# A mixer and 32-expert decoder layer on one core: expert stage without a pipeline over experts, gather through transposes, late loads issued by SyncE

### What is the reference?

```python
h = x
h = h + mixer(rmsnorm(h, norm_mix), w_in, ...) # attention, gated recurrence and pooling heads, then @ w_out
h = h + moe(rmsnorm(h, norm_moe), w_router, b_router, w1, b1, w2, b2)
return rmsnorm(h, norm_final)

def moe(h, ...):                               # T = 256 tokens, TOP_K = 4, N_EXPERTS = 32
    logits = xt @ w_router + b_router
    top_val, top_idx = lax.top_k(logits, TOP_K)
    gate = jax.nn.softmax(top_val, axis=-1)
    ...                                        # rows sorted by expert
    def expert_block(args):
        xb, e = args
        hh = xb @ w1[e] + b1[e]                # 1024 -> 2048
        glu = jnp.minimum(hh[:, 0::2], SWIGLU_LIMIT)
        lin = jnp.clip(hh[:, 1::2], -SWIGLU_LIMIT, SWIGLU_LIMIT)
        act = glu * jax.nn.sigmoid(SWIGLU_ALPHA * glu) * (lin + 1.0)
        return act @ w2[e] + b2[e]             # 1024 -> 1024
    ...                                        # gated sum over each token's four experts
```

### What does the change do?

On TensorE each item is now up(i), gather(i+1), combine(i-1), the transposes, down(i). The gather multiplies the one-hot matrix by whole rows (4 matmuls instead of 16 pairs over 8 chunks); ScalarE copies the rows, four transposes turn them round, and VectorE applies the gain. All eight chunks of expert 0 go to the ring and three of expert 1 to spare places; the refills after expert 0 are issued chunk by chunk. `w_out` lies in other slots of the `w2` ring, so that the first half of `w2[1]` can be loaded after `mix_part`. In the loop the transfers of w2(i) now stand ahead of those of w1(i), and at the end w1(31) is followed by w2(31) in four quarters. The five late loads move from ScalarE to SyncE, behind `w_out`; the load of the last gain moves behind ScalarE's loop.

```diff
@@ early places
-EARLY = 4
+EARLY = 3
+WOUT_SLOT = {6: 0, 7: 1, 0: 2, 1: 3, 4: 4, 5: 5, 2: 6, 3: 7}
@@ SyncE, mixer
             for n in range(4):
-                sp.dma_start(w2_ring[:, 1, 2 * n:2 * n + 2, :], w_out_v[:, 2 * n:2 * n + 2, :]).then_inc(wout_in[n], 16)
+                slot = WOUT_SLOT[2 * n]
+                sp.dma_start(w2_ring[:, 1, slot:slot + 2, :], w_out_v[:, 2 * n:2 * n + 2, :]).then_inc(wout_in[n], 16)
+            sp.dma_start(row_gain, norm_moe[0].rearrange("(a p j) -> p a j", p=P, j=2)
+                          ).then_inc(late_in, 16)
+            sp.dma_start(wr_sb[:, :, :], w_router[0].rearrange("(k p) e -> p k e", p=P)).then_inc(late_in, 16)
+            sp.dma_start(br_sb[:, :], b_router[0].partition_broadcast(P)).then_inc(late_in, 16)
+            sp.dma_start(moe_gain, norm_moe[0].rearrange("(k p) -> p k", p=P), allow_slow_non_contiguous=True
+                          ).then_inc(late_in, 16)
+            sp.dma_start(b2_sb[:, :], b2[0]).then_inc(late_in, 16)
...
-                        sp.dma_start(w1_early[n], w1_v[0, :, n // 2, n % 2, :]).then_inc(early_in[n], 16)
+                        sp.dma_start(w1_early[n], w1_v[1, :, n // 2, n % 2, :]).then_inc(early_in[n], 16)
                 sp.wait_ge(proj_done, 4 + k)
-                sp.dma_start(w1_ring[:, k, :], w1_v[1 if k < EARLY else 0, :, k // 2, k % 2, :]
-                             ).then_inc(w1_in[k // 2], 16)
-            sp.wait_ge(pv_mm, FOX_H)
-            sp.dma_start(w1_early[2], w1_v[0, :, 1, 0, :]).then_inc(early_in[2], 16)
+                sp.dma_start(w1_ring[:, k, :], w1_v[0, :, k // 2, k % 2, :]).then_inc(first_in[k], 16)
+            sp.dma_start(w1_early[2], w1_v[1, :, 1, 0, :]).then_inc(early_in[2], 16)
...
-            sp.wait_ge(mix_mm, 3)
             for g in range(2):
+                if g == 0:
+                    sp.wait_ge(mix_part, 1)
+                else:
+                    sp.wait_ge(mix_mm, 3)
                 sp.dma_start(w2_slots(1, g), w2_half[1, :, g, :]).then_inc(w2_in[1][g], 16)
-            sp.wait_ge(logit_mm, TC)
-            sp.dma_start(w1_early[3], w1_v[0, :, 1, 1, :]).then_inc(early_in[3], 16)
@@ SyncE, first refills, loop and last loads
-            for a in range(EARLY // 2, KC // 2):
-                sp.wait_ge(w1_used, 2 * a - EARLY + 2)
-                sp.dma_start(w1_slots(a), w1_pair[1, :, a, :]).then_inc(w1_in[a], 16)
+            for n, k in enumerate((4, 5)):
+                sp.wait_ge(w1_used, n + 1)
+                load_chunk(1, k, w1_in[2])
+            sp.wait_ge(w1_used, 4)
+            load_pair(1, 3)
+            sp.wait_ge(w1_used, 6)
+            load_chunk(1, 3, early_in[3])
+            load_chunk(2, 2, w1_in[1])
+            sp.wait_ge(w1_used, KC)
+            load_pair(2, 0)
+            for g in range(2):
+                sp.wait_ge(w2_used, g + 1)
+                sp.dma_start(w2_slots(0, g), w2_half[2, :, g, :]).then_inc(w2_in[0][g], 16)
+            for a in (2, 3):
+                sp.wait_ge(w1_used, KC + 2 * a - 2)
+                load_pair(2, a)
+            sp.wait_ge(w1_used, KC + 5)
+            load_chunk(2, 3, w1_in[1])
+            for g in range(2):
+                sp.wait_ge(w2_used, g + 3)
+                sp.dma_start(w2_slots(1, g), w2_half[3, :, g, :]).then_inc(w2_in[1][g], 16)
...
-            with sp.Fori(1, pairs) as j:
+            with sp.Fori(2, pairs - 1) as j:
                 i = j * 2
+                load_w1(i - 1)
+                load_w2(i, 0)
                 load_w1(i)
-                load_w2(i, 0)
-                load_w1(i + 1)
                 load_w2(i + 1, 1)
+            load_w1(n - 3)
+            load_w2(n - 2, 0)
+            load_w1(n - 2)
+            load_w1(n - 1)
+            e = (n - 1) % E
+            for q in range(4):
+                sp.wait_ge(w2_used, 2 * (n - 3) + q // 2 + 1)
+                sp.dma_start(w2_ring[:, 1, 2 * q:2 * q + 2, :].rearrange("p k n -> p (k n)"),
+                             w2_quarter[bass.ds(e, 1), :, q // 2, q % 2, :].rearrange("e p n -> (e p) n")).then_inc(last_in[q], 16)
@@ ScalarE, mixer
                 if s in SLOT_HEAD:
                     head_exp(SLOT_HEAD[s])
-                if s == 5:
-                    act.dma_start(row_gain, norm_moe[0].rearrange("(a p j) -> p a j", p=P, j=2)
-                                  ).then_inc(late_in, 16)
-                    act.dma_start(wr_sb[:, :, :], w_router[0].rearrange("(k p) e -> p k e", p=P)).then_inc(late_in, 16)
-                    act.dma_start(br_sb[:, :], b_router[0].partition_broadcast(P)).then_inc(late_in, 16)
-                    act.dma_start(moe_gain, norm_moe[0].rearrange("(k p) -> p k", p=P), allow_slow_non_contiguous=True
-                                  ).then_inc(late_in, 16)
-                    act.dma_start(b2_sb[:, :], b2[0]).then_inc(late_in, 16)
@@ ScalarE, one item
+            def item(i):
+                sigmoid(i)
+                rows_taken(i + 1)
+                act_transposed(i)
+                put_transposed(i)
+                y_copy(i)
@@ TensorE, gather
-                gather_chunks(b, range(KC), 0).then_inc(gather_mm, 1)
+                for c in range(TC):
+                    for g in range(2):
+                        last = pe.matmul(psum[g * SLOTS:(g + 1) * SLOTS, 0, :], pick[:, b, c, :],
+                                         xn[:, c, g * 512:(g + 1) * 512], start=c == 0, stop=c == TC - 1)
+                last.then_inc(gather_mm, 1)
+
+            def transpose_rows(i):
+                pe.wait_ge(xg_ready, i)
+                for j in range(4):
+                    last = pe.transpose(psum[:, 0, j * P:(j + 1) * P], xg[:, j * P:(j + 1) * P], ident[:, :])
+                last.then_inc(gatherT_mm, 1)
@@ TensorE, one item
-            def item(i, b, loaded):
-                gather(i, b)
-                transpose_act(i - 1, 1 - b)
-                up(i, b)
-                down(i - 1, 1 - b, loaded)
-                combine(i - 1)
+            def item(i, b, loaded, bias=False):
+                up(i, b)
+                gather(i + 1, 1 - b)
+                if bias:
+                    gated_bias(i - 1)
+                combine(i - 1, start=not bias)
+                transpose_act(i)
+                transpose_rows(i + 1)
+                transpose_put(i, b)
+                down(i, b, loaded)
@@ TensorE, last item
-            transpose_act(n - 2, 0)
-            down(n - 2, 0, 8 * n)
-            up(n - 1, 1)
-            combine(n - 2, second=3)
-            transpose_act(n - 1, 1, free=1)
-            down(n - 1, 1, 8 * n)
+            item(n - 2, 0, 8 * n)
+            up(n - 1, 1)
+            combine(n - 2)
+            transpose_act(n - 1)
+            transpose_put(n - 1, 1)
+            pe.wait_ge(actT_ready, n)
+            for k in range(KC):
+                if k % 2 == 0:
+                    pe.wait_ge(last_in[k // 2], 16)
+                down_chunk(k, 1)
```

More of the change, by code:

```diff
@@ L163, in build @@
         fox_o = xflat[:, 768:1792].rearrange("p (g n) -> p g n", g=2)
-        fox_sq = (gfT.rearrange("p a t -> p (a t)"), hT[:, 0:2, :].rearrange("p a t -> p (a t)"))
+        fox_sq = gfT.rearrange("p a t -> p (a t)")
         oT = {0: q_even[:, 0:2, :], 2: puT, 4: k_even[:, 0:2, :], 6: gqT}
-        h1T = take(KC, T, start=0)
-        xe = take(KC, SLOTS)
+        xe = take(KC, SLOTS, start=2 * D)
         put = take(2, TC, P)
@@ L172, in build @@
         comb = take(TC, P)
+        h1T = arena[:, at[0]:at[0] + KC * T].rearrange("p (k t) -> p k t", k=KC)
         glu = take(512)
@@ L232, in build @@
         w1_in = [sem(f"w1_in{a}") for a in range(KC // 2)]
-        early_in = [sem(f"early_in{k}") for k in range(EARLY)]
+        first_in = [sem(f"first_in{k}") for k in range(KC)]
+        early_in = [sem(f"early_in{k}") for k in range(EARLY + 1)]
+        last_in = [sem(f"last_in{q}") for q in range(4)]
         w2_in = [[sem(f"w2_in{b}_{g}") for g in range(2)] for b in range(2)]
@@ L636, in _ @@
             act.wait_ge(fox_div, 2)
-            act.activation(fox_sq[1], fox_o[:, 1, :], ACT.Square).then_inc(fox_sqd, 1)
+            act.activation(fox_sq, fox_o[:, 1, :], ACT.Square).then_inc(fox_sqd, 1)
             act.wait_ge(hgT_mm, 1)
@@ L671, in _, with rows_taken, act_transposed, put_transposed @@
                 act.activation(expo[:, c, :], logit[:, c, :], ACT.Exp, bias=negtop[:, c:c + 1]).then_inc(gate_exp, 1)
-            def transposed(i):
+            def rows_taken(i):
+                act.wait_ge(gather_mm, i + 1)
+                act.activation(xg, psum[:, 0, :], ACT.Copy).then_inc(xg_ready, 1)
+            def act_transposed(i):
                 act.wait_ge(actT_mm, i + 1)
-                act.activation(actT, psum[:, 1, :].rearrange("p (j s) -> p j s", j=4), ACT.Copy).then_inc(actT_ready, 1)
+                act.activation(actT, psum[:, 3, :].rearrange("p (j s) -> p j s", j=4), ACT.Copy).then_inc(actT_ready, 1)
+            def put_transposed(i):
```

(191 more changed lines are left out.)

13 lines of the change are left out of this document (10 added, 3 removed).

### What did one profiled run look like?

How to read it: one execution, slowest core, us unless ns; L and a number is a source line. 1 busy time by engine, 2 the same in 40 slices (tenths; PEclk the granted TensorE clock), 3 DMA queues, 4 the chain that set the end, 5 groups by cost and what they waited for, 6 DMA issues and landing times.

```text
span 1117.9 us, 13681 instructions
## 1 busy us (share of the span) xinstructions
PE 1045.1 (93%) x5479; PEld 499.1 (45%) x5479; DVE 313.0 (28%) x611; ACT 132.4 (12%) x249; POOL 45.4 (4%) x102
## 2 busy tenths in 40 slices
PE   6789999999999999999999999999999999999996
PEld 5678855344444444444444444444444433333532
DVE  3566333222222222222222222222222222212123
ACT  5422321000000000000000000000000000000002
POOL 6204000000000000000000000000000000000000
PEclk9989999999999999999999999999999999999998
DMA  9932458599999999999999999999999999999991
GB/s 285 365 86 98 174 203 357 243 422 425 427 429 430 428 427 430 428 427 430 429 427 430 427 429 429 427 429 429 427 429 429 428 429 429 429 429 428 427 423 42
DMA packets 48437, 422.46 MB, mean 378 GB/s; under 512 B 10018, under 2 KB 21282, under 8 KB 22978
## 3 DMA queue, kind: packets, MB, share of 16 engines
q1 hardware_dynamic: 41760, 421.28, 90.5%
q10 hardware_dynamic: 6658, 0.92, 0.6%
HBM read 421.14 MB, written 1.05 MB: 378 GB/s over the span
## 4 chain that ended last, share of the span: by engine, by line
PE 56%; DMA 39%; ACTq 2%; ACT 1%; DVE 1%; issue 1%; POOL 0%; SPq 0%; DVEq 0%; POOLq 0%
DMA w_ring<-in_w_dram 39%; PE psum L1406 24%; PE psum L1436 9%; PE psum L1175 6%; PE psum L1375 5%; PE psum L1297 2%; PE psum L1453 2%; PE psum L1197 1%; ACT arena L685 1%; PE psum L1400 1%; ACTq L616 1%; PE psum L1391 1%; ACTq L613 1%; PE psum L1219 0%; PE psum L1160 0%
## 5 line engine op out<-in xcount | busy, mean ns | idle before, releaser
L1406 PE MATMUL psum<-w_ring,arena 128*64 128x512 f32 x2016 | 443.6, 595 | 15.1 <-DMA w_ring<-in_w_dram 15.1
L1406 PEld LDWEIGHTS psum<-w_ring,arena 128*64 128x64 f32 x2016 | 140.9, 137 | 298.9 <-issue 257.7
L1436 PE MATMUL psum<-w_ring,arena 128*64 128x512 f32 x1024 | 225.3, 592 | 1.3 <-ACT arena L675 1.3
L1034 DVE TENSOR_SCALAR arena<-psum 128x512 f32<-128x512 f32 x32 | 22.1, 692 | 474.7 <-PE psum L1406 474.7
L1436 PEld LDWEIGHTS psum<-w_ring,arena 128*64 128x64 f32 x1024 | 72.7, 137 | 147.0 <-issue 145.0
L1375 PEld LDWEIGHTS psum<-arena,xn 128*128 128x128 f32 x1024 | 116.8, 192 | 25.3 <-issue 25.3
L1375 PE MATMUL psum<-arena,xn 128*128 128x64 f32 x1024 | 121.3, 277 | 0.5 <-DVE arena L1015 0.5
L1051 DVE TENSOR_TENSOR h<-h,psum 128x1024 f32<-128x1024 f32 x62 | 72.9, 1218 | 142.2 <-PE psum L1453 142.2
L1453 PE MATMUL psum<-arena 64*128 64x512 f32 x248 | 61.9, 616 | 21.3 <-ACT arena L685 21.0
L681 ACT ACTIVATE arena<-arena 128x512 f32<-128x512 f32 x32 | 20.2, 630 | 465.5 <-DVE arena L1034 465.5
L1175 PE MATMUL psum<-arena,w_ring 128*128 128x256 f32 x224 | 50.3, 382 | 0.0
(11 more groups left out here) (255 smaller groups left out, 497.8 us busy)
## 6 DMA issues: line engine op xcount, KB each, us to landing
w_ring<-in_w_dram SPq DMA_DIRECT2D x186, 2048.0 KB, 23.7
w_ring<-in_w_in_dram SPq DMA_DIRECT2D x11, 1024.0 KB, 13.3
w_ring<-in_w_dram SPq DMA_DIRECT2D x8, 1024.0 KB, 5.1
w_ring<-in_w_out_dram SPq DMA_DIRECT2D x4, 1024.0 KB, 11.7
arena<-in_w_dram SPq DMA_DIRECT2D x3, 1024.0 KB, 7.0
h<-in_x_dram SPq DMA_DIRECT2D x2, 512.0 KB, 4.6
spare<-in_w_dram SPq DMA_DIRECT2D x1, 1024.0 KB, 7.4
out_dram<-xn SPq DMA_DIRECT2D x2, 512.0 KB, 2.7
```

Source lines behind the costliest of these rows:

```text
L1034: dve.tensor_scalar(glu, pairs[:, :, 0], LIMIT, None, ALU.min).then_inc(glu_ready, 1)
L1406: last = pe.matmul(psum[g * SLOTS:(g + 1) * SLOTS, 3 + q, :], xe[:, k, :], w[:, g * F + q * 512:g * F + (q + 1) * 512], start=False, stop= ...
L1436: last = pe.matmul(psum[g * SLOTS:(g + 1) * SLOTS, 5, :], actT[:, k % 4, (k // 4) * SLOTS:(k // 4 + 1) * SLOTS], w2_ring[:, b, k, g * 512: ...
```

### How fast was the old version?

| what | before |
|---|---|
| time, median of 3 runs | 1123.14 us (1119.05 to 1123.72) |
| the profiled execution's time | 1119.57 us |
| its span | 1117.9 us |
| PE busy | 1045.1 us (93%) |
| DVE busy | 313.0 us (28%) |
| ACT busy | 132.4 us (12%) |
| DMA moved | 422.46 MB, mean 378 GB/s |
| chain that ended last, by engine | PE 56%, DMA 39%, ACTq 2% |
| mean granted TensorE clock | 0.99 |

### What did the forecast say?

Transfers were taken to bound the kernel from about 206 to 1090 us; minus 11.5 us ahead of the stream, 6 at its start and 4.5 at its end sum to 22 us off 1123.1, so 1101 us, range 1090 to 1113.

### Faster or slower?

Run time went down by 1.7%.

| what | before | after |
|---|---|---|
| time, median of 4 runs | 1122.52 us (1119.05 to 1123.72) | 1101.62 us (1101.26 to 1102.72) |
| ratio, 95% interval | | 0.9826 (0.9808 to 0.9843) |
| profiled execution, its span | 1119.57 us, 1117.9 us | 1101.52 us, 1099.5 us |

What follows compares the result with a forecast made beforehand.

Steps and rivals of the forecast that it cites:

- Transfers bound the loop, so PE's shorter item is worth nothing in it: Loop, about 206 to 1090 us: DMA full at 428 GB/s, bytes unchanged, so cheaper gather and shorter PE item gain nothing.
- The late loads on SyncE: minus 11.5 us: Ahead of the stream: SyncE issues two late loads, removing 9.5 us of stall and 2 us of slow clock; minus 11.5 us.
- The start of the stream: minus 6 us: First experts' weights: earlier loads and chunkwise refills shorten a gap of about 11 us, despite new short waits; minus 6 us.
- most of the gap should close: Stream's start, 3 GB/s between 195 and 200 us: most of the roughly 11 us gap was to go.
- such waits: Start of the stream: new short waits on down(0) and down(1) appear, allowed for within the minus 6 us.
- The end: minus 4.5 us, the last down projection 12 us behind the last landing: Behind the stream: without the skew, down(31) ends some 12 us after the last landing instead of 16.6; minus 4.5 us.
- The way to the other side, a clock that falls in every item,: Loop: unskewed items idle PE, clock falls to 0.5, assumed 3 us in 30 items; about 1190 us, chance of slower 0.07.
- The forecast's 22 us: Whole kernel: the sum of the gains at head, stream's start and end, 22 us off 1123.1.

### Why was the prediction right?

The main cause: fixed stretches ahead of and behind the stream of weights got shorter, while the stream itself kept its rate. The largest is a stall ahead of it. The five small late loads were issued by ScalarE at 41 to 57 us, while `w_in` and `w_out` were coming in at 350 to 430 GB/s; two of the issues took 5.9 and 7.6 us, ScalarE could not copy a projection meanwhile, and PE stood still for 9.6 us and had a granted clock of 0.63 in the next five. With only these loads moved to SyncE the old kernel took 1110.6 us instead of 1121.5; with only these put back on ScalarE the changed kernel took 1112.3 us instead of 1101.6. That is 11 us of the 21 us, found from both sides. The other 10 us belong to the new expert stage as a whole; how they divide is read from the traces, and no run takes its parts one by one.

Point by point, against the four steps of the forecast of 1101 us:

- *Transfers bound the loop, so PE's shorter item is worth nothing in it.* Right. Both kernels move 427 to 430 GB/s in the loop. 1.28 us of useless matmuls in each of 26 items, 33 us in all, left the time at 1101.66 against 1101.62 us; PE's waits for weights went from 57.6 to 25.8 us instead.
- *The late loads on SyncE: minus 11.5 us.* Right, measured 10.9 and 10.65 us, and 10.7 us between the starts of the first up projections. Nothing between the old stall and there took the time back, since PE is busy almost without a break from 60 us on. What the forecast left open is why an issue took 7.6 us. It goes with the transfers ahead and not with ScalarE: the same five issues by ScalarE 28 us later, when next to nothing else was moving, took 0.4 to 0.6 us each, and the old kernel took 1110.6 us with that alone. The Trainium skill, page "DMA: Bandwidth & Descriptors", section "Issuing engines are not separate DMA queues", says that transfers from the scalar, sync and gpsimd engines run on the same 16 DMA engines and interleave. These traces agree in that the other engine does not escape the wait: on SyncE, while the same weights were moving, two of the same loads took 3.9 and 5.2 us to issue.
- *The start of the stream: minus 6 us.* This is the term that was mis-sized: the two profiled executions give 3.1 us (the end of the stream moved by 13.8 us, 10.7 of which are the head). The step that failed is "most of the gap should close". The old gap at 195 to 206 us did close, but the order without the skew makes a new one at 215 to 221 us: the load of expert 3's second weights waits for the down projection of expert 1, which now comes behind a whole up projection and its activation. The forecast named such waits and took them as short. In this execution the granted clock made the wait longer: it was 0.72 from 215 to 220 us, behind a wait of PE of 1.5 us, and the down projection took 8.79 us instead of 7.1. This is not fixed by the order. In the profiled executions of two other kernels that are the same there (one with the late loads back on ScalarE, one with w2(31) ahead of w1(31) at the end) the clock stayed at 1.00 and the projection took 7.09 us; counted from the first up projection, the weights of the loop landed 1.5 and 2.0 us sooner than in the changed kernel. By these the term would be about 5 us. With two matmuls of no use in the wait the clock stayed at 1.00 too, and the median was 1099.5 us, 2.1 us less; this difference was not measured side by side, and that the added matmuls kept the clock is not shown.
- *The end: minus 4.5 us, the last down projection 12 us behind the last landing.* The size is right: 12.5 us against 17.0, that is 4.5 us less. The reason is shown only in part, and that the size fits is partly luck. The end does not hang on the last landing: PE waits for no transfer behind the last pair of w1(30), at 1047.01 us, and that up(31) ends when the stream does (1076.90 and 1076.0 us) is how two paths happen to meet. With only the late loads moved, the old kernel's stream ended 10.3 us sooner and its last down projection only 7.0 us sooner. What the order saves is work behind up(30): before, down(29) and down(30) both stood between up(30) and up(31), now only down(30), and from the end of up(30) to that of the last down projection there are 37.8 us instead of 44.3. But two other things changed in the same stretch. The matmuls that add the gated biases of the experts, 3.6 us, stood inside up(30), where PE waited for no more transfers, and stand now two items earlier, where it still waits; and a gather takes 1.7 us, and its transposes 0.4 us, instead of 3.7. No run separates these from the order. Whether w1 or w2 comes last matters: with w2(31) ahead of w1(31) the changed kernel took 1104.8 us, 3.2 us more; in its trace PE waited for the last chunks, its clock fell, and the matmuls of the last four chunks took 1.8 us longer. The four quarters of w2(31) were not tried alone; PE is not seen to wait for one of them.
- *The way to the other side, a clock that falls in every item,* did not happen. The clock was 1.00 in 600 to 658.5 us with PE busy 53.34 of 58.5 us. It did fall once in the changed kernel, at 215 to 220 us, as said.

The forecast's 22 us against 20.9 us measured owes something to luck: the start of the stream gave 3 us less than forecast, and the medians moved 2.5 us more than the spans of the two profiled executions, because the profiled execution of the old kernel (1119.57 us) lay near the lower end of its runs. By spans the change is 18.4 us.

The page "TensorE: Matmul & The Clock Gate" of the Trainium skill says, in Part 1, "the default state is throttled, and activity releases the throttle". That agrees with the rows of the old kernel at 50 to 60 us, where the clock went to 0.50 after PE had done nothing for five microseconds. The fall at 215 to 220 us is not settled by it: the same wait of PE was followed by 0.72 in one execution and by 1.00 in another.

### What carries over to other kernels?

When transfers are full for nine tenths of a kernel, look first at what lies ahead of the stream, at holes in its start and at what is left at its end; shorter compute in the loop changes waits, not time. Issue small loads when nothing large is moving, or on an engine with nothing waiting behind it: a chain of waits that shows the issue queue of a computing engine for several microseconds is a stall to take away. At the end, follow the chain back to the last transfer that an engine waits for, which need not be the last of the stream, and count the work behind it; take work out of that stretch and order the last transfers by it. Before a fall of the clock in one trace is explained or mended, see whether it is there in another execution of the same code.

### What did the runs show of the hardware?

- The 16 KB load of `b_router` took 5.94 us to issue from ScalarE at 350 to 390 GB/s, 5.22 us from SyncE at about 400 GB/s, and 0.60 us from ScalarE when next to nothing was moving. The 128 KB load of `b2` took 7.56 us from ScalarE at 390 to 430 GB/s and 0.60 us when next to nothing was moving; from SyncE it took 2.69 us while the rate fell from 396 to 19 GB/s. The 1 MiB issues of `w_out` took 0.37 to 0.75 us from SyncE just ahead of these.
- A wait of PE of one to two microseconds can be followed by slower matmuls, or not. In the changed kernel PE was busy 3.53 us of the five at 185 to 190 us and the clock stayed at 1.00, and 3.28 us at 210 to 215 us and it fell to 0.72; in the kernel with w2(31) ahead of w1(31) it was busy 3.27 us of the same five and the clock stayed at 1.00. What makes the one and not the other is left open here.
- The clock also fell where PE had been busy throughout: in the old kernel with the late loads on SyncE, PE was busy all of 1030 to 1050 us and the granted clock was 0.56 from 1040 to 1045 us, so that 16 matmuls took 6.36 us instead of 3.58.
